# The division by the softmax sum moved from VectorE to GpSimd

**Profiler page.** How to read it: one execution, slowest core, us unless ns; L and a number is a source line. 1 busy time by engine, 2 the same in 40 slices (tenths; PEclk the granted TensorE clock), 3 DMA queues, 4 the chain that set the end, 5 groups by cost and what they waited for, 6 DMA issues and landing times. The chain is left out here.

```text
span 3817.5 us, 28597 instructions
## 1 busy us (share of the span) xinstructions
PE 3123.8 (82%) x9562; PEld 1533.6 (40%) x9562; DVE 1952.5 (51%) x4410; ACT 800.0 (21%) x2167; POOL 898.3 (24%) x826
## 2 busy tenths in 40 slices
PE   6989898999887777777777777798989986777777
PEld 3444545444442232222223222444547772232222
DVE  1464543111247676676766765354442146676754
ACT  2344332100211111111111111233332021111111
POOL 0010000000004444444444444100000004444443
PEclk9989999999999999999999999999999998999999
DMA  5112513221219999999999999612533419999998
GB/s 196 35 36 102 190 66 112 87 88 55 70 41 421 422 420 422 415 412 422 408 422 411 418 415 421 241 51 77 201 108 105 143 67 392 421 421 421 415 421 334
DMA packets 226888, 985.58 MB, mean 258 GB/s; under 512 B 18883, under 2 KB 71029, under 8 KB 128437
## 3 DMA queue, kind: packets, MB, share of 16 engines
q0 software_dynamic: 113792, 815.86, 52.1%
q1 hardware_dynamic: 110928, 167.26, 13.1%
q10 hardware_dynamic: 2020, 0.62, 0.1%
HBM read 982.64 MB, written 1.05 MB: 258 GB/s over the span
## 5 line engine op out<-in xcount | busy, mean ns | idle before, releaser
L982 PE MATMUL banks<-ring,arena 128*128 128x512 f32 x1840 | 870.2, 618 | 291.1 <-ACT arena L1347 291.0
L982 PE MATMUL banks<-arena 128*128 128x512 f32 x1232 | 585.3, 621 | 222.2 <-ACT arena L1347 222.2
L1857 DVE SCALAR_TENSOR_TENSOR arena<-ring,arena 128x1024 f32<-128x1024 f32 x460 | 560.2, 1225 | 378.1 <-DMA ring<-in_peer_uv,arena 375.0
L577 POOL DMA_INDIRECT arena<-in_peer_uv,arena x308 | 345.4, 1122 | 1465.1 <-DVEq L1889 1042.1
L982 PEld LDWEIGHTS banks<-ring,arena 128*128 128x128 f32 x1840 | 339.9, 194 | 819.5 <-ACT arena L1347 468.2
L577 POOL DMA_INDIRECT ring<-in_peer_uv,arena x460 | 519.6, 1130 | 629.3 <-PE banks L982 611.6
L1347 ACT ACTIVATE arena<-ident,arena 128x128 f32<-128x128 f32 x768 | 266.3, 394 | 1593.8 <-DVE arena L1864 1593.8
L647 PE MATMUL banks<-hT,ring 128*128 128x512 f32 (+1 forms) x1536 | 530.6, 500 | 2.8 <-ACTq L1357 2.8
L1857 DVE SCALAR_TENSOR_TENSOR arena<-arena 128x1024 f32<-128x1024 f32 x308 | 375.1, 1225 | 271.6 <-DMA arena<-in_peer_uv,arena 269.8
L982 PEld LDWEIGHTS banks<-arena 128*128 128x128 f32 x1232 | 229.7, 195 | 576.0 <-ACT arena L1347 300.2
L647 PEld LDWEIGHTS banks<-hT,ring 128*128 128x128 f32 x1536 | 293.0, 193 | 217.7 <-issue 195.4
(11 more groups left out here) (225 smaller groups left out, 2670.2 us busy)
## 6 DMA issues: line engine op xcount, KB each, us to landing
ring<-in_w_mod SPq DMA_DIRECT2D x24, 2048.0 KB, 8.8
ring<-in_w_in SPq DMA_DIRECT2D x34, 1024.0 KB, 5.5
ring<-in_w_in SPq DMA_DIRECT2D x16, 2048.0 KB, 8.1
ring<-in_w_pq SPq DMA_DIRECT2D x8, 2048.0 KB, 8.0
ring<-in_w_oc SPq DMA_DIRECT2D x8, 1024.0 KB, 8.1
ring<-in_w_out SPq DMA_DIRECT2D x4, 2048.0 KB, 8.0
ring<-in_peer_uv,arena POOLq DMA_INDIRECT x460, 13.7
arena<-in_peer_uv,arena POOLq DMA_INDIRECT x308, 13.6
```

The lines of the kernel that those rows point to most:

```text
L577: pool.indirect_dma_start(out=e["rows"][g % R], out_offset=None, in_=table, in_offset=bass.IndirectOffsetOnAxis(ap=e["idx"][:, i, k % PK:k ...
L982: last = nc.tensor.matmul(bank[i % 2 + 2 * c][:, :], e["diag"][:, g % DB, :], e["rows"][g % R][:, D + 512 * c:D + 512 * (c + 1)], start=(k ...
L1857: v.scalar_tensor_tensor(out=e["junk"][:, g % 2, :], in0=e["rows"][g % R][:, 0:D], scalar=1.0, in1=e["tok"][:, i, :], op0=ALU.mult, op1=AL ...
```

**Starting point.**

| what | value |
|---|---|
| median of 3 runs | 3819.53 us |
| the profiled execution | 3819.47 us, span 3817.5 us |
| PE (TensorE) busy | 3123.8 us, 82% |
| DVE (VectorE) busy | 1952.5 us, 51% |
| ACT (ScalarE) busy | 800.0 us, 21% |
| POOL (GpSimd) busy | 898.3 us, 24% |
| mean granted clock of TensorE | 0.96 |

**Computes.**

```python
s_loc = einsum('bnqgrd,bnkgd->bngrqk', qb, kw) * scale      # latent keys
s_loc = where(valid, s_loc, NEG)
s_ctx = einsum('bnqgrd,bcgd->bngrqc', qb, kc) * scale       # context keys
s_sink = broadcast_to(sink)                                 # attention A only
p = softmax(concatenate([s_loc, s_ctx, s_sink], axis=-1))
o = p[..., :nk] @ vw + p[..., nk:nk + L] @ vc
```

**Change tried.** The two multiplications of each pair go to GpSimd, which waits for the reciprocal by a new semaphore, `probs_inverse`, and signals `probs_scaled` as VectorE did. VectorE keeps the reciprocal.

```diff
@@ gpsimd, after the loads at the start of the stage
+                if kind in ("attnA", "attnB"):
+                    a = arena_attn(0 if kind == "attnA" else 1)
+                    for m, (i, c) in enumerate(PAIRS[l]):
+                        lo, n = 0 if i < LT else SEQ, 8 * i + 2 * c
+                        pool.wait_ge(S["probs_inverse"], at("probs_inverse", m + 1))
+                        for side in range(2):
+                            sc = a["S"][:, m % NS, side, lo:512]
+                            last = nc.gpsimd.tensor_scalar(sc, sc, a["rinv"][:, n + side:n + side + 1], None, ALU.mult)
+                        last.then_inc(S["probs_scaled"], 1)
@@ vector
-                    def probs_scale(m):
-                        i, c = PAIRS[l][m]
-                        lo, n = 0 if i < LT else SEQ, 8 * i + 2 * c
-                        dve.wait_ge(S["probs"], at("probs", m + 1))
-                        link(v.reciprocal(a["rinv"][:, n:n + 2], a["rsum"][:, n:n + 2]))
-                        for side in range(2):
-                            sc = a["S"][:, m % NS, side, lo:512]
-                            last = v.tensor_scalar(sc, sc, a["rinv"][:, n + side:n + side + 1], None, ALU.mult)
-                        last.then_inc(S["probs_scaled"], 1)
-
                     nm = len(PAIRS[l])
                     score_max(0)
                     for m in range(nm):
                         if m + 1 < nm:
                             score_max(m + 1)
-                        probs_scale(m)
+                        i, c = PAIRS[l][m]
+                        n = 8 * i + 2 * c
+                        dve.wait_ge(S["probs"], at("probs", m + 1))
+                        v.reciprocal(a["rinv"][:, n:n + 2], a["rsum"][:, n:n + 2]).then_inc(S["probs_inverse"], 1)
```

More of the change, by code:

```diff
@@ L240, in signals @@
         return dict(bias_turned=nbias, bias_ready=nbias, prep_var=NT, prep_std=NT, prep_qk=NT, qk_T=NT + nq, qk_copied=NT + nq,
-                    scores=na, score_max=na, probs=na, probs_scaled=na, probs_T=na, probs_copied=na,
+                    scores=na, score_max=na, probs=na, probs_inverse=na, probs_scaled=na, probs_T=na, probs_copied=na,
                     heads_out=nq, heads_copied=nq)
```

**Outcome.** The edit cost 1.7% of the run time.

The kernel after takes 3883.23 us, the median of 4 runs (3882.63 to 3883.86), against 3819.07 us for the kernel before beside it: 64.2 us more. The ratio is 1.0168, with a 95% interval of 1.0155 to 1.0181. The profiled execution has a span of 3881.0 us.

What follows compares the result with a forecast made beforehand. The prediction took a ring through TensorE and VectorE over two pairs to bound the attention stages. Wide pairs 15 us, narrow 5 and filling and emptying 4 made 24 us more, rounded to 3843 us, range 3827 to 3872.

Steps and rivals of the forecast that it cites:

- VectorE's relief: Wide pairs: 0.88 us a pair leaves VectorE but not the ring, so VectorE gets idle time, waiting for scores.
- the ring and its halving: Wide pairs: the two-pair ring changes by GpSimd minus VectorE, divided by two; 7.83 us, 3.92 a pair, 0.48 more.
- the 0.08 us of slack: Wide pairs: cutting out what VectorE waits for itself leaves about 0.08 us in the two-pair ring of 6.89.
- the size of GpSimd's pass: GpSimd's scaling: VectorE's 0.68 us pass plus a quarter, 0.85 us on 512 columns; 0.5 in narrow pairs.
- upper case: GpSimd's scaling: a pass of 1.3 us would give about 3870 us for the kernel.
- The handover: Between VectorE's reciprocal, GpSimd's scaling and the transposes: one more handover, 0.2 us.
- the sum of the wide and narrow pairs: Four attention stages: 15 us over 32 wide pairs and 5 us over 16 narrow ones.
- a cost of filling and emptying: Start and end of the four attention stages: about 1 us each, 4 us.

**Why the direction was right and the size wrong.**

**The main cause.** The forecast was 3843 us, between 3827 and 3872. The kernel became slower, by 64.2 us to 3883.23 us, because the scaling moved to an engine that takes 3.10 us for the two passes of a wide pair where VectorE took 0.88, and because the passes stand in a ring of dependences: transposes, values, the next scores, their maximum, the reciprocal, the scaling, and the transposes two pairs later. Before, VectorE's own work set the pace of the wide pairs, 6.89 us for two, and the ring lay 0.08 us below it; now the ring sets it, at 9.09 us, 1.10 us more a pair. Narrow pairs grew from 4.12 to 5.37 us for two, 0.63 a pair. Over 32 wide and 16 narrow pairs that makes 35 + 10 = 45 us. With GpSimd's passes cut to 8 columns (the others left unscaled), and all waits and handovers kept, the kernel took 3813.63 us, no different from the 3817.7 us before: the length of the passes is what costs. With TensorE's scores issued one pair earlier, which takes the values and scores out of the ring and leaves the passes as they are, it took 3852.26 us; the same order with VectorE scaling gave no difference (3815.58 us against 3817.7).

**Right: VectorE's relief brings nothing.** The prediction said that VectorE, although it had hardly any idle time, would only wait for scores instead. VectorE was what set the 3.44 us of a wide pair before: with the scores issued earlier and VectorE still scaling, which takes the values and scores out of the ring, the pair kept its 3.44. But the ring lay only 0.08 us in two pairs below VectorE's own work, so that taking 0.88 us a pair off VectorE gave next to nothing. With GpSimd's passes at 8 columns, 0.30 us each, a wide pair took 3.29 us against 3.44, VectorE waited 0.86 us for scores, and the whole kernel showed no measurable difference.

**Right: the ring and its halving.** The prediction said that each wide pair pays half of what the scaling and its handover grow by, because the ring spans two pairs, less the 0.08 us of slack. The two passes grew by 2.22 and the handover by 0.06 (0.19 us from the start of the reciprocal to the scaling before, 0.25 after); 2.28 less 0.08 is 2.20, and the ring grew by 2.20.

**Wrong: the size of GpSimd's pass.** The prediction had no row of arithmetic on GpSimd. It put a quarter on VectorE's slower pass of 0.68 us and took 0.85 us for 512 columns and 0.5 for 256; it gave 1.3 us as an upper case. The trace has 1.56 and 0.92. The handover, taken as 0.2 us more, was 0.06. This mis-sized term carries 25 of the 40 us by which the forecast was too low, and the range was anchored on it: with 1.10 and 0.63 us a pair in place of 0.48 and 0.29 the sum of the wide and narrow pairs is 45 us in place of 20. The upper case was summed wrongly too: with passes of 1.3 us the prediction's own terms give about 3862 us (1.84 / 2 a wide pair, so 29 us; about 9 for the narrow ones, scaled alike; 4 for the stages), not the 3870 that it names. The Trainium skill, "GPSIMD Engine Reference", section "Engine selection", calls one-input element work on GpSimd roughly line-rate; the measurement, 1.56 us against 0.48 us for the same multiplication on VectorE, says otherwise and decides.

**Wrong: TensorE's clock was left out.** The sum held each part of the ring at the length that it had before. But TensorE now waited 2 to 4 us for GpSimd in every second wide pair, and behind some of these waits, not behind each, its groups ran at the lower of its two levels: after a wait of 3.30 us eight transposes took 1.97 us, not 1.09, with a granted clock of 0.50 (1.2 GHz) in that stretch; after one of 2.45 us, in a later stage, they took 1.09 at a clock of 1.00. The granted clock of the four attention stages fell from between 0.86 and 0.93 to between 0.75 and 0.84, and the first product behind one of them took 30.44 us, not 27.73. With every second wait filled by transposes that nobody reads, the clock in the stages was 0.89 to 0.97, that product took 27.73 us, and the kernel took 3866.06 us. So 15 to 17 of the 64 us are the clock's; a little of that can be time that the kernel before lost too, as the clock in two of the stages came out above its own. The Trainium skill, "TensorE: Matmul & The Clock Gate", section "What's actually happening", has two states only, 1.2 and 2.4 GHz, and the idle engine in the lower one; the trace agrees, with a granted clock of 0.50 where the group took 1.97 us and of 1.00 where it took 1.09.

**Not seen: a cost of filling and emptying.** The prediction set 4 us for the start and end of the four stages. With the waits filled, the four stages together were 45.7 us longer than in the kernel before, and the pairs alone make 45, so nothing near 4 us is left for it; it was not measured by itself. The two parts, 45 us for the ring and 15 to 17 for the clock, give 60 to 62 of the 64 us. The remaining 2 to 4 us are not assigned.

**Contention played almost no part.** GpSimd and VectorE both work on SBUF. GpSimd's 64 wide passes have a mean of 1560 ns, and the longest is 1567. Two of them took 3.10 us together while VectorE stood idle for nearly all of them (from 298.99 us, VectorE from 301.90), and 3.10 us as well beside VectorE's copies and maximum (from 304.61 us, VectorE at work from 305.37). VectorE's maximum (1.22 us) and its scaled copy (0.68) have the lengths that they had before. Only its copy of two columns of the sink became longer, from a mean of 160 ns to 207, which makes 1.1 us over 24 copies on an engine that waits anyway. With GpSimd's passes at 8 columns the mean was 168 ns; that GpSimd holds the copy up is likely from this, and not shown.

**What to carry to other kernels.**

Before an operation is moved off a busy engine, find the ring of dependences beside it and ask if the operation leaves the ring. If it stays in, the difference of the two engines' durations counts, divided by the number of pairs that the ring spans (here 2.20 / 2 us), and the relief of the first engine is worth no more than the distance between its own load and the ring (here 0.08 us in two pairs). Where the new engine has no row in the trace, give the range the room that this lack deserves, or measure one pass first. Where TensorE is in the ring, a longer wait can cost twice: once as the wait, and again as slower matmuls behind it (here 45 and 15 to 17 us).

**What the runs showed of the hardware.**

GpSimd's multiplication by a column of scalars in float32 took 305 ns on 8 columns, 922 ns on 256 and 1560 ns on 512 (means), over 128 partitions. Between 256 and 512 that is (1560 - 922) / 256 = 2.49 ns a column, and from there 922 - 638 = 284 ns stay as the fixed part; for 8 columns this gives 304 ns, and 305 was measured. VectorE does the same operation in 481 ns on 512 columns. Waking GpSimd cost little: from the start of the reciprocal to the scaling 0.25 us passed, against 0.19 on VectorE itself. TensorE's extra transposes, 14 or 6 ahead of every second wait, made the kernel 15 to 17 us faster while they added to its busy time.
